# Cross-attention's output projection in two halves of 512 columns, with the third norm and the router tile by tile

### What is the reference?

```python
def memory_cross_attention(h, m, wq, wk, wv, wo):        # S = D_MODEL = 1024, 4 heads, 256 memory tokens
    ...
    o = jnp.einsum('bhqk,bkhd->bqhd', p, v).reshape(B, S, D_MODEL)
    return o @ wo

def moe_ffn(h, router_w, router_b, w_up, b_up, w_down, b_down):   # top 4 of 32 experts
    ht = h.reshape(T, D)
    logits = (ht @ router_w + router_b).astype(jnp.float32)
    top_vals, top_idx = lax.top_k(logits, TOP_K)
    ...

    x = x + memory_cross_attention(h, m, xattn_wq[l], xattn_wk[l], xattn_wv[l], xattn_wo[l])
    h = rms_norm(x, norm_ffn_g[l])
    x = x + moe_ffn(h, router_w[l], router_b[l], ...)
```

### What was edited?

The `wo` product goes by two halves of 512 columns. All four high chunks stay in one buffer `woP`, and the low part of a chunk is written over the chunk itself, in the ring. The first half needs two chunks split, so the second chunk is split during the attention's softmax steps (at step 8), not behind them. The second half completes one tile of `xres` per eight slices; the norm of that tile, its turn, router product and top four go along tile by tile in new orders on the three engines. `h3` shrinks from eight tiles to four, in the ring's places that are free by then; from the fifth tile on the scaling waits for the store and the turn of earlier ones.

```diff
-        woH = [sb(f"woH{i}", [P, KT, 256], FR, 96 + 16 * i) for i in range(2)]
-        woL = [sb(f"woL{i}", [P, KT, 256], FR, 104 + 16 * i) for i in range(2)]
+        woP = sb("woP", [P, 4, KT, 256], FR, 96)
-        h3 = sb("h3", [P, TT, D], F, 0)
+        h3 = [sb("h3a", [P, 2, D], F, 0), sb("h3b", [P, 2, D], F, 24)]
+        h3_of = lambda t: h3[t % 4 // 2][:, t % 2, :]
+        WO_COLS = (1, 0, 2, 3)
...
         def o_bank(n):
-            return PS[:, n % 8 if n < 3 * TT else n % 2, 0:256]
+            return PS[:, n if n < TT else n % 2, :]
...  ScalarE
-                if c >= 2:
-                    act.wait_ge(s_mm["o"], TT * (c - 1))
-                nc.scalar.copy(woH[c % 2][:], ring[:, slot_of[g_o + c]]).then_inc(s_dhi, 1)
+                nc.scalar.copy(woP[:, WO_COLS[c]], ring[:, slot_of[g_o + c]]).then_inc(s_dhi, 1)
...
-            split_wo(1)
+                if step == TT:
+                    split_wo(1)
...
-            z_square(0)
-
-            for t in range(1, TT):
-                if t >= 4:
-                    h3_turned_out(t - 4)
+            for t in range(TT):
                 z_square(t)
-                z_root(t - 1)
-                if t == 6:
-                    logits_out(0)
-            z_root(TT - 1)
-            h3_turned_out(4)
-            logits_out(1)
-            h3_turned_out(5)
-            h3_turned_out(6)
-            logits_out(2)
-            h3_turned_out(7)
+                z_root(t)
+                if t:
+                    h3_turned_out(t - 1)
+                if t in (3, 5, 7):
+                    logits_out((t - 3) // 2)
+            h3_turned_out(TT - 1)
             logits_out(3)
...  VectorE
-                nc.vector.tensor_tensor(woL[c % 2][:], ring[:, slot_of[len(chunks) - 4 + c]], woH[c % 2][:].bitcast(F),
+                nc.vector.tensor_tensor(ringL[:, slot], ring[:, slot], woP[:, WO_COLS[c]].bitcast(F),
                                         ALU.subtract).then_inc(s_dlv, 1)
...
-            wo_lo(1)
-            for n in range(3 * TT):
-                add_residual("o", n, o_bank)
-                if n in (TT - 1, 2 * TT - 1):
-                    wo_lo(n // TT + 2)
+                if step == TT:
+                    wo_lo(1)
+
+            def add_attention(n):
+                dve.wait_ge(s_mm["o"], n + 1)
+                xs = xres[:, n % TT, 512 * (n // TT):512 * (n // TT + 1)]
+                nc.vector.tensor_tensor(xs, xs, o_bank(n), ALU.add).then_inc(s_dr["o"], 1)
+
+            for n in range(TT):
+                add_attention(n)
+                if n in (1, 3):
+                    wo_lo(n // 2 + 2)
...  z_scale
+                if t >= 4:
+                    dve.wait_ge(s_h3s, 16 * t)
+                    dve.wait_ge(NZ["turned"], 2 * (t - 3))
...
-            for t in range(TT + 8):
-                if t < TT:
-                    add_residual("o", 3 * TT + t, o_bank)
-                if 1 <= t <= TT:
-                    z_mean(t - 1)
-                if 2 <= t <= TT + 1:
-                    z_scale(t - 2)
-                if 7 <= t <= TT + 6:
-                    logits(t - 7)
-                if t >= 8:
-                    one_hot(t - 8)
+            for t in range(TT):
+                add_attention(TT + t)
+                if t >= 4:
+                    one_hot(t - 4)
+                z_mean(t)
+                z_scale(t)
+                if t >= 3:
+                    logits(t - 3)
+            one_hot(4)
+            for t in range(5, TT):
+                logits(t)
+                one_hot(t)
...  TensorE
-            for c in range(4):
-                pe.wait_ge(s_dlv, 4 + c + 1)
+            for half in range(2):
+                pe.wait_ge(s_dlv, 4 + 2 * (half + 1))
+                lows = slice(0, 4, 3) if half == 0 else slice(1, 3)
+                wide = slice(2 * half, 2 * half + 2)
                 for t in range(TT):
-                    n = TT * c + t
+                    n = TT * half + t
                     if n >= 8:
-                        pe.wait_ge(s_dr["o"], n - 7 if n < 26 else n - 1)
+                        pe.wait_ge(s_dr["o"], n - 7 if n < 10 else n - 1)
                     tile = slice(P * t, P * (t + 1))
+                    o = o_bank(n).rearrange("p (c n) -> p c n", c=2)
                     for k in range(KT):
-                        for i, (a, b) in enumerate(((oxH, woH), (oxH, woL), (oxL, woH))):
-                            ins = pe.matmul(o_bank(n), a[:, k, tile], b[c % 2][:, k, :],
+                        wh, wl = woP[:, wide, k, :], ringL[:, lows, k, :]
+                        for i, (a, b) in enumerate(((oxH, wh), (oxH, wl), (oxL, wh))):
+                            ins = pe.matmul(o, a[:, k, tile], b,
                                             start=(k == 0 and i == 0), stop=(k == KT - 1 and i == 2))
+                        if half and t in (3, 5, 7) and k == 3:
+                            router((t - 3) // 2)
                     ins.then_inc(s_mm["o"], 1)
-                    if n >= 27:
-                        turn_z(n - 27)
-                    if n == 29:
-                        router(0)
-                    elif n == 31:
-                        sum_groups(0)
-                        router(1)
-
-            turn_z(5)
-            sum_groups(1)
-            turn_z(6)
-            router(2)
-            turn_z(7)
-            sum_groups(2)
+                    if half and t:
+                        turn_z(t - 1)
+                    if half and t in (3, 5, 7):
+                        sum_groups((t - 3) // 2)
+
+            turn_z(TT - 1)
             router(3)
             sum_groups(3)
```

More of the change, by code:

```diff
@@ L322, in build @@
                   + [(w_out, 256 * c) for c in range(4)] + [(wq, 256 * c) for c in range(4)]
-                  + [(wo, 256 * c) for c in range(4)])
+                  + [(wo, 256 * c) for c in WO_COLS])
         used = ([("in", n) for n in (2, 14, 18, 22, 26, 30, 34, 42, 50, 62, 70)]
@@ L327, in build @@
                 + [("out", 8 * (c + 1)) for c in range(4)] + [("q", 4 * (c + 1)) for c in range(4)]
-                + [("o", 8 * (c + 1)) for c in range(4)])
+                + [("o", 8), ("o", 8), ("o", 16), ("o", 16)])
         N_IN, g_out = 11, 19
@@ L422, in o_bank, with z_square_count, z_root_count @@
         def o_bank(n):
-            return PS[:, n % 8 if n < 3 * TT else n % 2, 0:256]
+            return PS[:, n if n < TT else n % 2, :]
+        def z_square_count(t):
+            return 2 * t + 1
+        def z_root_count(t):
+            return 2 * t + 2
         GM, ZB, CB, LG_, LB, NG = 0, 8, 12, 16, 20, 24
@@ L515, in _ @@
                 sp.wait_ge(norms["z"]["scaled"], t + 1)
-                sp.dma_start(h3_dram[P * t:P * (t + 1), :], h3[:, t, :]).then_inc(s_h3s, 16)
+                sp.dma_start(h3_dram[P * t:P * (t + 1), :], h3_of(t)).then_inc(s_h3s, 16)
             def load_chunk(t, c, w, e, j, released):
@@ L1212, in z_square @@
             def z_square(t):
-                act.wait_ge(s_dr["o"], 24 + t + 1)
+                act.wait_ge(s_dr["o"], TT + t + 1)
                 if t:
-                    act.wait_ge(NZ["stats_by_scalar"], square_of(t - 1))
+                    act.wait_ge(NZ["stats_by_scalar"], z_square_count(t - 1))
                 nc.scalar.activation(sig[:], xres[:, t, :], ACT.Square,
@@ L1219, in z_root @@
             def z_root(t):
-                act.wait_ge(NZ["stats_by_vector"], square_of(t))
+                act.wait_ge(NZ["stats_by_vector"], z_square_count(t))
                 nc.scalar.activation(st8[:, 2, t:t + 1], st8[:, 1, t:t + 1], ACT.Sqrt
@@ L1902, in wo_lo @@
                 dve.wait_ge(s_dhi, N_IN + 8 + c + 1)
-                nc.vector.tensor_tensor(woL[c % 2][:], ring[:, slot_of[len(chunks) - 4 + c]], woH[c % 2][:].bitcast(F),
+                slot = slot_of[len(chunks) - 4 + c]
+                nc.vector.tensor_tensor(ringL[:, slot], ring[:, slot], woP[:, WO_COLS[c]].bitcast(F),
                                         ALU.subtract).then_inc(s_dlv, 1)
@@ L1949, in z_mean @@
             def z_mean(t):
-                dve.wait_ge(NZ["stats_by_scalar"], square_of(t))
+                dve.wait_ge(NZ["stats_by_scalar"], z_square_count(t))
                 nc.vector.tensor_scalar(st8[:, 1, t:t + 1], st8[:, 0, t:t + 1], 1.0 / D, RMS_EPS, ALU.mult, ALU.add
@@ L1954, in z_scale @@
             def z_scale(t):
-                dve.wait_ge(NZ["stats_by_scalar"], root_of(t))
+                dve.wait_ge(NZ["stats_by_scalar"], z_root_count(t))
                 nc.vector.reciprocal(st8[:, 3, t:t + 1], st8[:, 2, t:t + 1]).then_inc(NZ["stats_by_vector"], 1)
-                dve.wait_ge(NZ["stats_by_vector"], root_of(t))
-                nc.vector.scalar_tensor_tensor(out=h3[:, t, :], in0=xres[:, t, :], scalar=st8[:, 3, t:t + 1],
+                dve.wait_ge(NZ["stats_by_vector"], z_root_count(t))
+                if t >= 4:
+                    dve.wait_ge(s_h3s, 16 * t)
```

(41 more changed lines are left out.)

### Where does the old version spend its time?

The page is one execution under the profiler, slowest core; times in us unless marked ns, Lnnn a source line. Parts: engine busy times, 40 slices in busy tenths (PEclk is TensorE's granted clock), DMA queues, the critical chain, the costliest instruction groups (busy, mean ns, idle before and its releaser), DMA issues.

```text
span 2318.4 us, 41683 instructions
## 1 busy us (share of the span) xinstructions
PE 2181.9 (94%) x14731; PEld 1742.5 (75%) x14865; DVE 1794.7 (77%) x2020; ACT 1268.4 (55%) x1437; POOL 358.8 (15%) x311
## 2 busy tenths in 40 slices
PE   5999998799989977999999999999999999999995
PEld 4789977698856956777877777777777777877773
DVE  5599989815043376899989898898998989998885
ACT  4422265604142145666766666666666666776554
POOL 0000000020002102222211221122122112221112
PEclk8899999999999988999999999999999999999997
DMA  4211141321101036989988798789788888997777
GB/s 156 72 38 55 37 148 38 125 68 37 55 19 33 10 133 241 385 307 343 402 296 315 292 343 291 278 332 350 295 325 303 300 296 346 397 342 307 278 260 249
DMA packets 113300, 515.58 MB, mean 222 GB/s; under 512 B 11424, under 2 KB 45397, under 8 KB 63714
## 3 DMA queue, kind: packets, MB, share of 16 engines
q1 hardware_dynamic: 97810, 467.28, 52.0%
q0 software_dynamic: 13504, 44.24, 7.9%
q10 hardware_dynamic: 1904, 2.90, 0.5%
HBM read 477.12 MB, written 37.36 MB: 222 GB/s over the span
## 4 chain that ended last, share of the span: by engine, by line
PE 75%; DVE 11%; issue 7%; DMA 4%; ACT 3%; DVEq 0%; POOLq 0%; ACTq 0%; POOL 0%; SPq 0%
PE PS L2901 14%; PE PS L2902 12%; PE PS L2375 10%; PE PS L2904 9%; PE PS L2928 5%; PE PS L2788 4%; PE PS L2630 4%; PE PS L2893 3%; PE PS L2864 2%; DVE wlo L2120 2%; PE PS L2916 1%; ACT whi L1289 1%; DMA raw<-in_exp_w_up 1%; PE PS L2732 1%; PE PS L2701 1%
## 5 line engine op out<-in xcount | busy, mean ns | idle before, releaser
L2120 DVE TENSOR_TENSOR wlo<-raw,whi 128x2048 fp32r<-128x2048 f32 x384 | 869.9, 2287 | 99.7 <-ACT whi L1289 88.9
L1289 ACT CAST whi<-raw 128x2048 fp32r<-128x2048 f32 x384 | 725.2, 1911 | 118.9 <-DMA raw<-in_exp_w_down 55.3
L2901 PE MATMUL PS<-whi,xhi 128*128 128x512 f32 x1024 | 424.2, 414 | 12.7 <-issue 9.3
L2902 PE MATMUL PS<-wlo,xhi 128*128 128x512 f32 x1024 | 400.4, 391 | 0.0
L2904 PE MATMUL PS<-whi,xlo 128*128 128x512 f32 x768 | 301.8, 393 | 0.0
L2902 PEld LDWEIGHTS PS<-wlo,xhi 128*128 128x128 f32 x1024 | 193.3, 189 | 39.9
L2901 PEld LDWEIGHTS PS<-whi,xhi 128*128 128x128 f32 x1024 | 194.2, 190 | 37.8 <-DVE wlo L2120 0.7
L2901 PE MATMUL PS<-whi,hhi 128*128 128x512 f32 x512 | 206.8, 404 | 8.7 <-DVE wlo L2120 5.3
L2902 PE MATMUL PS<-wlo,hhi 128*128 128x512 f32 x512 | 200.6, 392 | 0.0
L2904 PEld LDWEIGHTS PS<-whi,xlo 128*128 128x128 f32 x768 | 144.8, 189 | 31.9
L2904 PE MATMUL PS<-whi,hlo 128*128 128x512 f32 x384 | 150.7, 392 | 0.0
(11 more groups left out here) (439 smaller groups left out, 4234.9 us busy)
## 6 DMA issues: line engine op xcount, KB each, us to landing
raw<-in_exp_w_up SPq DMA_DIRECT2D x256, 1024.0 KB, 8.0
raw<-in_exp_w_down SPq DMA_DIRECT2D x128, 1024.0 KB, 7.3
ring<-in_w_in SPq DMA_DIRECT2D x11, 1024.0 KB, 5.8
xres<-in_x SPq DMA_DIRECT2D x4, 1024.0 KB, 10.3
ring<-in_xattn_wk SPq DMA_DIRECT2D x4, 1024.0 KB, 9.2
ring<-in_xattn_wv SPq DMA_DIRECT2D x4, 1024.0 KB, 6.1
ring<-in_w_out SPq DMA_DIRECT2D x4, 1024.0 KB, 12.3
xres<-in_x SPq DMA_DIRECT2D x2, 2048.0 KB, 8.2
```

The source lines that it names most:

```text
L1289: nc.scalar.copy(whi[:, chunk_slot(c, NSPL), :], raw[chunk_slot(c, NRAW)][:]).then_inc(s_whi, 1)
L2120: nc.vector.tensor_tensor(wlo[:, chunk_slot(c, NSPL), :], raw[chunk_slot(c, NRAW)][:], whi[:, chunk_slot(c, NSPL), :].bitcast(F), ALU.subtract
L2901: pe.matmul(o, hi[:, k, :], wh, start=k == 0 and bias is None, stop=False)
L2902: pe.matmul(o, hi[:, k, :], wl, start=False, stop=False)
```

### How long did it take before?

| what | value |
|---|---|
| time, median of 3 runs | 2323.01 us (2319.06 to 2325.57) |
| span of the profiled execution | 2318.4 us |
| TensorE matmul busy | 2181.9 us (94%) |
| VectorE busy | 1794.7 us (77%) |
| ScalarE busy | 1268.4 us (55%) |
| cast of one `wo` chunk on ScalarE, L1177 | 1901 ns |
| low part of one `wo` chunk on VectorE, L1903 | 2824 ns |
| residual add of 128x256 on VectorE, L1847 | 420 ns |

### What happened to the run time?

About level: a run takes 0.36% more time than it did.

| | before | changed |
|---|---|---|
| time, median | 2321.17 us (2319.06 to 2325.57, 4 runs) | 2329.56 us (2322.42 to 2334.16, 4 runs) |
| ratio to before | | 1.0036, 95% interval 1.0022 to 1.0049 |
| span of the profiled execution | 2318.4 us | 2320.7 us |
| TensorE matmul busy | 2181.9 us | 2180.0 us |
| VectorE, ScalarE busy | 1794.7, 1268.4 us | 1795.7, 1268.8 us |

The account below looks back on a forecast made before the run. TensorE's output projection, running without pause, was taken to set when the last tiles are normed and routed. The terms -5 + 4.7 + 6 - 1 + 1.5 gave about 6 us more: 2329 us expected, 2320 to 2338.

Parts of the forecast that it names:

- Wider matmuls: In the output projection, 768 matmuls of 256 columns (92.2 us) become 384 of 512 (87.0 us), saving 5 us.
- More turns, router products and sums ahead of the last matmul: Two more tiles turned, two router products and two group sums move before the projection's last matmul: plus 4.7 us.
- Two waits of 3 us each for the logits' copy: After tiles 3 and 5 of the projection, the group sum leaves TensorE idle 3 us, twice: plus 6 us.
- Behind the last matmul 13.7 us, shrinking by about 1 us: From the projection's last matmul to the last one-hot, 13.7 us shrink by perhaps 1 us, with two scalings fewer queued.
- The split of the second weight chunk inside attention: The second chunk's split, now inside attention, may delay attention's chain by 1 to 2 us.
- The strongest way to the other side: In the projection, earlier copies keep waits under 1 us and the last tiles' chain closes 4 us earlier: about 2319 us.

### Why was the prediction right, and which of its terms were not?

The prediction said 2329 us: some 6 us slower than the 2323.01 us that the kernel before had measured till then. The time was 2329.56 us, 8.4 us more than the 2321.17 us measured beside it, and 7.3 us more in a second series (2327.21 against 2319.9). That the time came within 1 us of 2329 is luck; the direction and the mechanism are not. The main cause it named is the one that was shown: **TensorE works through its instructions in order, and the change puts the small matmul that sums the router's partial logits directly behind a tile's turn (its transposition), where it must wait for a copy that ScalarE makes late.** With nothing but these sums moved into the next tile's matmuls, the kernel took 2319.39 us where the changed kernel beside it took 2327.21: 7.8 us, about the whole of the loss. In the traces the projection shrank from 103.6 to 97.5 us by it. What attention lost besides (3.9 us) is balanced by what the stretch behind the last matmul gained (4.2 us).

Term by term:

- **Wider matmuls: 5 us saved, not half. Right.** 24 matmuls of 256 columns took 2.88 us before, which is 0.120 us each; 24 of 512 columns took 5.57 us in the changed kernel, 0.232 each, or 0.228 in an undisturbed tile (5.47 us). Over the projection 92 us become 88 at that pace. Half as many matmuls still move the same columns.
- **More turns, router products and sums ahead of the last matmul: 4.7 us. Right.** With the sums moved and no wait left, the projection took 97.5 us against 97.1 before: so what the width saves nearly pays for what was moved in; 0.4 us remain, where the prediction's two terms give -0.3.
- **Two waits of 3 us each for the logits' copy. Right in place and length, incomplete in effect.** In the first profiled execution TensorE idled 2.75 and 2.74 us, 5.5 us in all; the projection took 103.6 us there, and 97.5 with the sums moved. In another execution of the same kernel the granted clock was 0.50 behind each of the waits, and the next tile's 24 matmuls took about 8.0 us in place of 5.6: 2.4 us more each time. A price for the clock was missing from this term. It fits the wider scatter, too: the changed kernel ranged from 2322 to 2338 us over ten runs, with the sums moved it ranged from 2317 to 2326 over eleven, and the kernel before from 2318 to 2326 over thirty. It explains a part of it at most: of the 15.6 us between the two profiled executions of the changed kernel, 5.7 lie in the projection, and 8.3 ahead of attention or behind the last one-hot.
- **Behind the last matmul 13.7 us, shrinking by about 1 us. Wrong in both numbers.** The 13.7 us came from the last step of the chain of waits at 839.07 us, taken for the last one-hot. It was not: from there the chain shows only "issue", while VectorE's timeline goes on with the one-hots of the last tiles to 843.82 us. The stretch was 18.4 us, and it shrank by 4.2 us to 14.2. Before, VectorE had three tiles' scalings and all eight tiles' one-hot rows (from which the experts' work is placed) to do there, one behind the other; now it has one scaling and five tiles' one-hots. The prediction counted two scalings fewer and left out the three tiles' one-hots.
- **The split of the second weight chunk inside attention: 1 to 2 us. Too small: 3.9 us.** In the softmax steps without value products VectorE waited 2.23 us for the cast and subtracted for 2.29 us, and nothing of the chain could go by. TensorE idled 4.14 us, and its first value product took 3.58 us in place of 1.98, at a granted clock of 0.50: 5.6 us behind, of which 1.7 came back because the kernel before lost as much to the clock at attention's end. The prediction priced neither the pause in full nor the clock. Cut into quarters and moved to the steps with value products, where both engines idle, the split cost 0.3 to 0.5 us in the traces.

So the sum of 6 us met the traces' 6.1 us by luck, with errors that cancel: 2.4 us too little in attention, 0.8 us too little in the projection, and behind the last matmul a gain that was 3.2 us too small. The rest of the way to 8.4 us may be what the waits cost where the clock fell: the three stages together were 13.5 us longer than before in the execution whose clock fell in the projection, and 6.1 us longer in the one whose clock held there. In how many of the other runs it fell is not known. The strongest way to the other side, waits under 1 us and a last chain that closes 4 us earlier, to make 2319 us, names half of what happened: the last chain did shorten by 4 us, and the waits did not. With the waits removed too, the kernel is level with the kernel before (0.9996, 0.9988 to 1.0005), and with the split in quarters besides it is faster (0.9983, 0.9974 to 0.9993).

### What carries over to other kernels?

When work is woven tile by tile into an engine's list, follow each inserted instruction's input through the other engines' lists: a short operation placed one tile too early holds the long ones behind it, and the cure is to place it where its input is old. A large operation on a helper engine belongs in the steps where that engine idles, in pieces that fit the idle time. And read the end of a stage from the timeline of the engine that ends it, not from the last named step of the chain.

### What was not expected of the hardware?

The timeline of TensorE in the execution of 2338.09 us of the changed kernel (in brackets the idle time before, and what ended it):

```profile
808.52 1.06 PE L2784 MATMUL PS<-stack,lgs 128*128 128x32 f32 x4 [2.75 <-ACT lgs L1242]
809.39 0.77 PE L2802 MATMUL PS<-woP,oxH 128*128 128x512 f32 x1
...
810.39 0.63 PE L2802 MATMUL PS<-woP,oxL 128*128 128x512 f32 x1
```

A matmul of 512 columns takes 0.63 us here, and 0.39 ahead of the wait. A wait of 2.75 us on TensorE was enough to bring it back at the granted clock 0.50 in one execution, and waits of the same length (2.75 and 2.74 us) left it at 1.00 in another of the same kernel. The Trainium skill's page "TensorE: Matmul & The Clock Gate", Part 1, calls the number of slow matmuls at a kernel's start variable from run to run of one kernel; the two profiles here show the like in the middle of a kernel. So the same two waits made the projection 6.1 us longer in one execution and 11.8 us in the other, against the 97.5 us that it took with the sums moved.

The conversion of eight indices per partition on VectorE takes 0.15 to 0.17 us in the other tiles, but once in the tail it took about ten times as long, in the changed kernel as before. The timelines of VectorE and of GpSimd in the changed kernel:

```profile
844.51 1.54 DVE L1981 CAST IXf<-IX 128x8 f32<-128x8 uint32 x1
```

```profile
843.69 2.33 POOL L698 TENSOR_TENSOR bdn<-bdn,bdn 32x1024 fp32r<-32x1024 f32 x1 [74.84 <-ACT bdn L1255]
```

The two end within 0.03 us of each other, and in the kernel before as well (1.76 us there, behind the same GpSimd subtraction). All six profiles of this case show it, with 1.54 to 1.98 us. The page "SBUF — State Buffer" of the Trainium skill, section "SBUF: two separate sides", describes a port pair that GpSimd and certain kinds of VectorE instruction hold one at a time, for a whole instruction. The rows fit that; whether this conversion is of such a kind no run here shows, and none tried the subtraction elsewhere. It stands on the way to the last one-hot with about 1.4 us.
